# Hybrid decoder layer on eight cores: the keys' unit placed ahead of the first output unit, and the last pass's output products and second down half done row by row

**Profile.** How to read it: one execution, slowest core, us unless ns; L and a number is a source line. 1 busy time by engine, 2 the same in 40 slices (tenths; PEclk the granted TensorE clock), 3 DMA queues, 4 the chain that set the end, 5 groups by cost and what they waited for, 6 DMA issues and landing times.

```text
span 1661.0 us, 27414 instructions; the slowest of 8 cores (1638.8 to 1661.0 us)
## 1 busy us (share of the span) xinstructions
PE 1340.7 (81%) x8636; PEld 658.0 (40%) x8636; DVE 962.6 (58%) x1941; ACT 743.7 (45%) x1334; POOL 204.8 (12%) x255
## 2 busy tenths in 40 slices
PE   3466763568899799998798999888899998886994
PEld 2242442223344355443443444344344443432441
DVE  1341356434556488666674666656757675666744
ACT  1343232244574466434644544465355445534520
POOL 1120110101121000122210001213000021210001
PEclk9787665688899999999999999999999999987997
DMA  9999969977993533795234444753344442232441
GB/s 168 193 211 204 198 169 282 191 186 157 171 175 102 193 121 128 166 246 168 77 127 153 153 152 153 174 163 114 129 158 153 153 174 80 102 134 82 153 153 76
DMA packets 65437, 259.21 MB, mean 156 GB/s; under 512 B 8226, under 2 KB 29858, under 8 KB 41586
## 3 DMA queue, kind: packets, MB, share of 16 engines
q1 hardware_dynamic: 52482, 211.36, 37.9%
q0 software_dynamic: 12816, 46.11, 19.1%
HBM read 258.57 MB, written 60.45 MB: 192 GB/s over the span
## 4 chain that ended last, share of the span: by engine, by line
PE 53%; DMA 17%; DVE 13%; issue 8%; ACT 5%; POOL 2%; DVEq 1%; ACTq 0%; SPq 0%; POOLq 0%
PE pb L546 30%; PE pb L553 11%; PE pb L869 7%; DMA Wb<-W 6%; DMA sb_wbuf<-W 4%; DVE sb_stat L1129 2%; DMA sb_wbuf<-Wb 2%; DVE sb_S L1252 2%; DMA metakv<-sb_kv 1%; POOL sb_rs L1422 1%; DMA sb_xTb<-cwv 1%; ACT sb_tg L977 1%; ACT sb_xe L1006 1%; DMA ss_s0f<-s 1%; DMA hs<-ss_s0f 1%
## 5 line engine op out<-in xcount | busy, mean ns | idle before, releaser
L546 PE MATMUL pb<-sp_ke,sb_wbuf 128*128 128x512 bf16 x1408 | 314.4, 381 | 2.7 <-ACT sp_ke L1074 1.5
L546 PEld LDWEIGHTS pb<-sp_ke,sb_wbuf 128*128 128x128 bf16 x1408 | 136.4, 98 | 160.9 <-issue 7.4
L553 PE MATMUL pb<-sb_wbuf,sb_xTb 128*128 128x512 bf16 x576 | 144.0, 400 | 9.9 <-ACT sb_v_st L957 4.6
L553 PE MATMUL pb<-sb_wbuf,sp_xTb 128*128 128x512 bf16 x576 | 142.8, 397 | 9.7 <-DMA sb_wbuf<-Wb 9.2
L546 PE MATMUL pb<-sb_xTb,sb_wbuf 128*128 128x512 bf16 x448 | 108.2, 400 | 21.1 <-DMA sb_wbuf<-Wb 6.5
L1219 DVE TENSOR_TENSOR sb_xe<-sb_xe,sb_masks 128x512 bf16<-128x512 bf16 x136 | 62.2, 477 | 85.4 <-ACT sb_xe L1006 83.1
L977 ACT ACTIVATE sb_tg<-pb 128x512 f32<-128x512 f32 x108 | 63.8, 594 | 106.9 <-PE pb L553 104.0
L1091 ACT ACTIVATE sp_rg<-pb 128x512 f32<-128x512 f32 x88 | 52.6, 598 | 128.0 <-PE pb L546 128.0
L546 PE MATMUL pb<-sp_xTb,sb_wbuf 128*128 128x512 bf16 x448 | 103.1, 383 | 6.4 <-ACT sb_v_st L957 3.4
L869 PE MATMUL pb<-sb_wbuf,sb_xe 128*128 128x512 bf16 x448 | 98.3, 379 | 0.0
L546 PE MATMUL pb<-ss_xTw,sb_wbuf 128*128 128x256 bf16 (+1 forms) x288 | 43.1, 313 | 53.4 <-DMA sb_wbuf<-W 36.8
(11 more groups left out here) (261 smaller groups left out, 2237.3 us busy)
## 6 DMA issues: line engine op xcount, KB each, us to landing
sb_wbuf<-Wb SPq DMA_DIRECT2D x134, 1024.0 KB, 5.1
sb_wbuf<-W POOLq DMA_DIRECT2D x24, 1024.0 KB, 15.8
Wb<-sb_wbuf SPq DMA_DIRECT2D x24, 1024.0 KB, 12.8
Wb<-W POOLq DMA_DIRECT2D x11, 1024.0 KB, 13.0
sb_xe<-xtok SPq DMA_DIRECT2D x34, 256.0 KB, 5.8
y<-sp_x SPq DMA_DIRECT2D x16, 512.0 KB, 3.0
ss_s0f<-s SPq DMA_DIRECT2D x8, 512.0 KB, 5.4
ss_kTc<-s SPq DMA_DIRECT2D x8, 512.0 KB, 5.6
```

The costliest lines, as they stand in the source:

```text
L546: ins = pe.matmul(pb[b][:, 0:n], lhsT=w[:, k, c4 * 128:(c4 + 1) * 128], rhs=rhs(k), start=(k == 0), stop=(k == 7))
L553: ins = pe.matmul(pb[b][0:m, :], lhsT=lhs(k), rhs=w[:, k, :], start=(k == 0), stop=(k == 7))
```

**Old kernel.**

| what | value |
|---|---|
| time, median of 3 runs | 1666.51 us (1665.99 to 1670.43) |
| the profiled execution's own time | 1662.05 us |
| its span, slowest core (core 7) | 1661.0 us |
| spans of the eight cores | 1638.8 to 1661.0 us |
| granted TensorE clock, mean | 0.905 to 0.908 |
| busy: TensorE, VectorE, ScalarE, GpSimd | 81%, 58%, 45%, 12% |
| share of the last-ending chain: TensorE, DMA, VectorE | 53%, 17%, 13% |
| weight loads from the bf16 copy, 1024 KB each | 134, median 5.1 us from issue to landing |
| token loads, 256 KB each | 34, median 5.8 us |

**Task.**

```python
def trunk_layer(x, ...):
    qa, ka, va, hq, hf, hi, hg, ga, gb = split_columns(x @ w_in_l)
    o_attn, attn_state = attn_fn(qa, ka, va)            # sliding window 128, GQA
    q, k, v, log_f = hgrn_gates(hq, hf, hi, lb)
    o_hg, hg_state = hgrn_fn(q, k, v, log_f)            # gated linear recurrence
    o_hg = rms_norm(o_hg, norm_g_l) * jax.nn.silu(hg)
    merged = jax.nn.sigmoid(ga) * o_attn + jax.nn.sigmoid(gb) * o_hg
    x = layer_norm(DEEPNORM_ALPHA * x + merged @ w_out_l, ln1_g_l, ln1_b_l)
    ffn_out, conv_state = conv_ffn(x, conv_buf, w_up_l, conv_w_l, conv_b_l, w_down_l)
    x = layer_norm(DEEPNORM_ALPHA * x + ffn_out, ln2_g_l, ln2_b_l)
```

**Change tried.** In the merges of passes 1 to 3 the keys' unit of the next pass and its first block come ahead of the first output unit, and the other three blocks move up one place; as the order of the units changes, so do their slots and the places of their loads. In the last pass both output units are taken up first, and each row does its first and second half in turn, then its layer norm; the load that was issued at the second output unit is issued after the last output product. In the last down half each row passes through its three units in turn.

```diff
         if not nxt:
-            put(st, ("unit", U_O), ("mtr", 0))
+            put(st, ("unit", U_O), ("unit", U_O + 1), ("mtr", 0))
             for j in range(4):
                 if j < 2:
                     put(st, ("mrg", j + 2))
-                put(st, ("wo", j, 0), *([("mtr", j + 1)] if j < 3 else []))
-            put(st, ("unit", U_O + 1))
-            for j in range(4):
-                put(st, ("wo", j, 1), *([("xb", j - 1)] if j else []), ("ln1", j), *([("xtr", j - 1)] if j else []))
+                put(st, ("wo", j, 0), *([("mtr", j + 1)] if j < 3 else []), ("wo", j, 1), *([("xb", j - 1)] if j else []), ("ln1", j))
+                if j:
+                    put(st, ("xtr", j - 1))
             put(st, ("xb", 3), ("xtr", 3))
             return
         ku, kd, vu, kv = keys(nxt)
+        put(nxt, *ku, kd[0])
         put(st, ("unit", U_O), ("mtr", 0))
-        put(nxt, *ku)
         for j in range(4):
-            put(nxt, kd[j])
+            if j < 3:
+                put(nxt, kd[j + 1])
             if j < 2:
                 put(st, ("mrg", j + 2))
             put(st, ("wo", j, 0), *([("mtr", j + 1)] if j < 3 else []))
...
         if not nxt:
-            for g in range(6):
+            for g in range(3):
                 dn(g)
+            for j in range(4):
+                for g in (3, 4, 5):
+                    put(st, *([("unit", U_DN + g)] if j == 0 else []), ("dn", 1, g - 3, j))
             return
...
-                    if i + NWB - 1 < len(UNITS) and UNITS[i + NWB - 1] not in CAST:
+                    if i + NWB - 1 < len(UNITS) and UNITS[i + NWB - 1] not in CAST and (st, u) != (NST - 1, U_O + 1):
                         load(i + NWB - 1)
...
                 elif kind == "wo" and s[2] == 0:
                     load_tokens(st, s[1], 1)
+                elif kind == "wo" and (st, s[1]) == (NST - 1, 3):
+                    load(INDEX[st, U_O + 1] + NWB - 1)
```

**Predicted.** The prediction took TensorE, 81% busy, to bound the kernel, with the change acting on the merges where it stops for VectorE or loads. Its terms, -16 + 5 + 3 = -8 us, gave 1658.5 us, range 1650 to 1666.

**Outcome.** The edit saved 0.8% of the run time.

| what | before | changed |
|---|---|---|
| time, median of the runs made together (4 each) | 1667.17 us | 1655.84 us |
| ratio | | 0.992, 95% interval 0.9891 to 0.9948 |
| the profiled execution's own time, span of its slowest core | 1662.05, 1661.0 us | 1651.27, 1650.2 us |
| spans of the eight cores | 1638.8 to 1661.0 us | 1636.7 to 1650.2 us |
| chain that ended last: TensorE, issue | 53%, 8% | 48%, 10% |

The account below looks back on a forecast made before the run.

Parts of the forecast that it names:

- its terms (-16, +5 and +3 us): Whole kernel: 16 us off in the middle merges, 5 us on in the last merge, 3 us on in the last down half.
- Middle merges, forecast 7, 5 and 4 us: Three middle merges: load waits for the keys' slot, free about 6 us earlier, so both waits go; 16 us off.
- The first term: First middle merge: 7 us off, where the wait was 5.65 us and the next eight matmuls took 3.57 us.
- The key block in front brings little, and row 3 loses its filler for 1.4 us: Middle merges: VectorE's merging bounds the front, so the block brings little; row 3 loses about 1.4 us of ScalarE's copy.
- Last merge, forecast +5 us: Last merge, row by row: each row waits on VectorE for a token reload; about 1522 against 1516.7, 5 us on.
- The term for one reload, 2.6 us: Last merge: reload part of each of four rows, counted as 0.7 + 2.6 + 0.7 + 4.5; at best 2.4 us.
- Second down half, forecast +2 to 3 us for the third unit's load: Last down half: third unit lands 5.1 us after its slot frees, wanted after 3.5 us; adds 2 to 3 us.
- None of the tail is saved: Tail: four last normalizations stay behind the last matmul in VectorE's order, 5 us each; the row order saves nothing.
- The rival, that the mixers behind the merges give the gain back: Following mixers give the middle merges' gain back, the last pass's 8 us remain: 1674 us; chance of slower 0.10.

**Why the prediction was right, and where its sizes were off.**

The main cause of the gain is the order of the load queue in the three middle merges. The queue issues loads in program order. Before, the load issued at the keys' unit needed the first output unit's slot, which comes free when the fourth output row is done; while the queue waited for that, the token reloads behind it waited too. With the keys' unit and its blocks ahead, the load needs the keys' slot, free 6 us earlier: in merge 3 of core 7 the queue sat 13.70 us over the two weight loads instead of 19.80, and TensorE's wait of 3.54 us for the value weights and VectorE's of 5.20 us for tokens went. With the middle merges changed alone the kernel took 1648.7 us against 1664.5 us; with one wait added that holds only the queue back to the fourth output row, and all else the same, it took 1664.1 us.

- **Forecast 8 us off, 1658.5 us; measured 11.3 us off, 1655.8 us.** The sum by stages, in the medians of the eight cores, is -14.0 us in the middle merges, +6.1 us in the last, and +0.8 us from there to the end: -7.2 us. That this is so near the forecast's -8 us is in part luck, as its terms (-16, +5 and +3 us) were off by about 2, 1 and 2 us and the misses nearly cancel. The rest of the measured time, some 4 us, is not located; in the four kernels of the other runs stages and medians agree within 2 us, so it is the changed kernel that came out shorter than its stages. In the profiled executions core 7 reached merge 1 at 517.6 us instead of 520.8, though the work ahead of it is the same. The latest core's arrival there lay between 517.6 and 529.0 us over the six profiled executions of all kernels, so single executions differ by more than what is missing.
- **Middle merges, forecast 7, 5 and 4 us: measured 5.0, 4.5 and 4.6.** The mechanism held. The first term was over-sized for the median core: it was read from core 7, the slowest, where TensorE waited 5.65 us in merge 1; that core did gain 6.5 us there (54.3 to 47.8), the median core 5.0. The changed merge 1 takes the same time on all cores within 0.5 us, where before it spread over 2.2 us.
- **The key block in front brings little, and row 3 loses its filler for 1.4 us.** Both held: the front, from the first transposition to the fourth, takes 13.18 us in both kernels (13.37 us in merge 3 before), the new wait is 1.37 us, and with the block in front but the queue held the three merges were only 1.3 us shorter in all than in the kernel before (52.1, 51.6, 52.2 against 52.8, 51.9, 52.5). The two nearly cancel: the block takes 1.73 us of TensorE's time out of the merge, into the wait of 2.04 us for the first merged row, and row 3's new wait gives 1.37 us back. The forecast left one thing unsaid: in a run that moved the unit and left its blocks where they were, the three merges gave 5 us and not 14, because the slot is free only when the fourth key block is done. The place of the blocks counts, as the thing that frees the slot and not as filler.
- **Last merge, forecast +5 us: measured +6.1.** The mechanism held. The one token buffer of a row is reloaded between its halves, 2.5 to 3.4 us each, which put 12.3 us of waiting on VectorE (core 7). The term for one reload, 2.6 us, was close; 2.7 to 3.6 us was waited, 1.9 us more over the four rows. In a run that gave three of the four rows a second place for their tokens, loaded ahead, the stage fell from 49.7 to 40.5 us, against 43.6 us in the kernel before. So the row order without these three reloads is 3 us better than the old order, and sharing the buffer cost it 9.
- **Second down half, forecast +2 to 3 us for the third unit's load: measured 1.6 us of waiting on core 7, 1.5 to 2.1 us on the eight.** The forecast's own figures, 5.1 us for the load to land less the 3.5 us until it is wanted, make 1.6 us; the 3 us in its sum were more than that. The load landed 4.8 us after its issue. Over the eight cores the down products took 40.0 us in the median, to VectorE's last residual, against 38.3. The up products ahead of them gave 1.1 us back (77.7 against 78.8 us), as the granted clock over their first 11.7 us was 0.79 to 0.89 instead of 0.75 to 0.78. So from the last transposition to the end of the span it is 143.8 us against 143.0, 0.8 us more; on core 7 it is 0.2. The faster start of the up products was not forecast.
- **None of the tail is saved.** This held: from VectorE's last residual to the end it is 23.5 us before and after. The four last normalizations stand behind the last product in VectorE's order, so that rows finished early wait. Moving them was not tried.
- **The rival, that the mixers behind the merges give the gain back, did not come about.** From the end of merge 1 to the start of merge 2 the eight cores took 282.5 to 285.5 us after, 282.5 to 285.0 before; the next two such stretches moved by -0.6 and +0.9 us in the median. The waits of the value rows for VectorE and ScalarE inside the merge kept their sizes (0.48, 0.82 and 1.31 us in merge 3 of core 7, in both kernels).

A wait can cost clock as well. On core 7 of the kernel before, behind the waits for weights in merges 1 and 2 (5.65 and 3.34 us), TensorE's next eight matmuls took 3.57 and 3.38 us, at a granted clock of 0.50 and 0.54, where they take 1.89 us at the full 2.4 GHz (the lower level is 1.2 GHz). Not every wait did: in merge 3 the eight behind the wait of 3.54 us took 1.89 us. There the key block behind the wait of 2.04 us at the front took 3.44 us, at 0.53, while behind the same 2.04 us in merges 1 and 2 it took 1.89. In the merges of the changed kernel the granted clock is 1.00, and it was 0.94 to 0.97. The Trainium skill, "TensorE: Matmul & The Clock Gate", section "What's actually happening", says that the throttled state is the default and that activity releases it. The trace agrees in so far as the low clock stood behind idle time, and the merges in which the long waits are gone run at 1.00.

Three of the four reloads of 256 KB in the last merge of core 7 had nothing else of the queue beside them and landed in 2.5 to 2.8 us; the fourth, with a weight load issued right behind it, took 3.4 us. The Trainium skill, "DMA: Bandwidth & Descriptors", section "Latency and other measured facts", gives about 2 us as a transfer's fixed cost. The landings lie above that, but no run here separates a fixed part from the rest.

**What to carry to other kernels.**

Where one queue issues loads in program order, look for what its longest wait is waiting for, and at every load behind it: an order in which the slot needed next is one that is freed early can be worth more than filler for the compute engines. A new order of rows shortens the reuse distance of every buffer that a row shares between its parts; count those reloads, as they go straight onto the path. A finished row gains nothing while its next step stands behind another row's last one in an engine's program.

**What was not expected of the hardware.**

The granted clock at the start of the last pass's up products differed between two kernels, both with a wait of 1.48 us right ahead of them; the changed kernel had waited longer ahead of its last transposition (8.85 us, against 4.13). Core 7, changed kernel and kernel before:

```profile
1508.28:1520.00 11.72, 11.72 (x49) 5.08 (x50) 6.36 (x14) 6.23 (x9) 0.00 (x0) 0.89 0.18 56
```

```profile
1520.51:1532.20 11.69, 11.69 (x42) 4.70 (x43) 5.01 (x12) 6.11 (x9) 0.00 (x0) 0.76 0.05 8
```

That is seven matmuls more at the same busy time, some 1.5 us, about as much as the load wait in the down half cost on this core. The longer wait does not decide it: in the kernel with second places for the tokens all eight cores waited 7.9 to 8.1 us ahead of that transposition, and over the first 11.7 us of the up products six of them had 0.76 or 0.77 and two 0.86 and 0.87. No run here shows what does.
